# GpSimd joins the two probability maps, VectorE scales the attention outputs

**Profile.** How to read it: one execution, slowest core, us unless ns; L and a number is a source line. 1 busy time by engine, 2 the same in 40 slices (tenths; PEclk the granted TensorE clock), 3 DMA queues, 4 the chain that set the end, 5 groups by cost and what they waited for, 6 DMA issues and landing times.

```text
span 3213.3 us, 44460 instructions
## 1 busy us (share of the span) xinstructions
PE 3038.5 (95%) x18057; PEld 2849.7 (89%) x18057; DVE 1302.8 (41%) x1626; ACT 703.6 (22%) x1210; POOL 956.5 (30%) x509
## 2 busy tenths in 40 slices
PE   6999898989999999998999978888989999999998
PEld 6989887979999999997999745666979999999998
DVE  4221175153333333336332467844153333333335
ACT  4110263140000000003111077734140000000003
POOL 2333101333333333332333322101333333333331
PEclk8999799999999999999999989989999999999999
DMA  4122313101111111111222320066101111111111
GB/s 155 46 70 74 92 40 118 54 27 47 39 46 39 39 46 39 46 39 33 92 62 76 112 75 28 1 223 216 53 27 46 39 46 39 39 46 39 46 39 66
DMA packets 217554, 200.93 MB, mean 63 GB/s; under 512 B 8369, under 2 KB 175694, under 8 KB 216930
## 3 DMA queue, kind: packets, MB, share of 16 engines
q1 hardware_dynamic: 182114, 147.93, 14.7%
q10 hardware_dynamic: 35328, 51.45, 4.6%
HBM read 166.30 MB, written 33.06 MB: 62 GB/s over the span
## 4 chain that ended last, share of the span: by engine, by line
PE 84%; DVE 8%; ACT 3%; issue 2%; ACTq 1%; DVEq 1%; POOLq 1%; DMA 1%; POOL 0%; SPq 0%
PE PS L1769 22%; PE PS L1773 22%; PE PS L1775 22%; PE PS L1905 2%; PE PS L1902 2%; PE PS L1906 2%; PE PS L1196 1%; DVE XLO L2345 1%; PE PS L1150 1%; DVE F L2352 1%; DVE F L2356 1%; DVE P L1416 1%; PE PS L1230 1%; POOLq L1704 1%; PE PS L1180 1%
## 5 line engine op out<-in xcount | busy, mean ns | idle before, releaser
L1703 POOL TENSOR_TENSOR WHI<-WRAW,ZERO 128x1024 fp32r<-128x1024 f32 x197 | 376.5, 1911 | 1788.2 <-PE PS L1769 1597.8
L1769 PE MATMUL PS<-XHI,WHI 128*128 128x384 f32 x3288 | 756.4, 337 | 24.2 <-DVE XLO L2330 17.4
L1773 PE MATMUL PS<-XLO,WHI 128*128 128x384 f32 x3288 | 749.6, 335 | 0.0
L1775 PE MATMUL PS<-XHI,WLO 128*128 128x384 f32 x3288 | 749.1, 335 | 0.0
L1769 PEld LDWEIGHTS PS<-XHI,WHI 128*128 128x128 f32 x3288 | 585.5, 189 | 44.8 <-issue 19.7
L1773 PEld LDWEIGHTS PS<-XLO,WHI 128*128 128x128 f32 x3288 | 589.3, 189 | 0.0
L1775 PEld LDWEIGHTS PS<-XHI,WLO 128*128 128x128 f32 x3288 | 588.3, 188 | 0.0
L1705 POOL TENSOR_TENSOR WLO<-WRAW,WHI 128x1024 fp32r<-128x1024 f32 x197 | 492.2, 2498 | 28.0
L2462 DVE TENSOR_TENSOR F<-F,PS 128x1152 f32<-128x1152 f32 x175 | 237.0, 1354 | 276.6 <-PE PS L1775 276.6
L2193 ACT ACTIVATE HHI<-HF 128x1152 fp32r<-128x1152 f32 x44 | 51.5, 1171 | 989.4 <-DVEq L2437 989.4
L1769 PE MATMUL PS<-HHI,WHI 128*128 128x384 f32 x1056 | 244.0, 339 | 5.3 <-DVE HLO L2439 5.3
(11 more groups left out here) (318 smaller groups left out, 2903.8 us busy)
## 6 DMA issues: line engine op xcount, KB each, us to landing
WRAW<-in_ffn_w_in_dram SPq DMA_DIRECT2D x88, 512.0 KB, 3.8
WRAW<-in_ffn_w_out_dram SPq DMA_DIRECT2D x44, 512.0 KB, 3.6
KC<-in_cache_k_dram SPq DMA_DIRECT2D x16, 1024.0 KB, 9.3
VC<-in_cache_v_dram SPq DMA_DIRECT2D x16, 1024.0 KB, 6.6
WRAW<-in_mlstm_w_in_dram SPq DMA_DIRECT2D x24, 512.0 KB, 3.9
xs_scratch<-F ACTq DMA_DIRECT2D x2, 4608.0 KB, 13.1
F<-xs_scratch ACTq DMA_DIRECT2D x2, 4608.0 KB, 13.8
WRAW<-in_kv_w_dram SPq DMA_DIRECT2D x16, 512.0 KB, 3.8
```

The costliest lines, as they stand in the source:

```text
L1703: pool.tensor_tensor(WHI[par][:, :, :], WRAW[par][:, :, :], bc(bc(ZERO[:, 0], KT), P), ALU.add)
L1769: mm = pe.matmul(out[:, c, :], wh, rhs_hi[:, chunk(c)], start=first, stop=False)
L1773: pe.matmul(out[:, c, :], wh, rhs_lo[:, chunk(c)], start=False, stop=False)
L1775: mm = pe.matmul(out[:, c, :], wl, rhs_hi[:, chunk(c)], start=False, stop=last)
```

**Timings so far.**

| what | before |
|---|---|
| time, median of 3 runs (lowest to highest) | 3215.76 us (3213.03 to 3233.37) |
| time of the profiled execution | 3215.13 us |
| span of the profiled execution | 3213.3 us |
| PE busy over the span | 3038.5 us (95%) |
| DVE busy | 1302.8 us (41%) |
| ACT busy | 703.6 us (22%) |
| POOL busy | 956.5 us (30%) |
| stretch 1851 to 2108 us (the 64 items): PE, DVE, ACT, POOL busy | 212.21, 187.30, 193.81, 54.57 us |

**Computes.**

```python
s = jnp.einsum('bqhjd,bkhjd->bhjqk', q, k_all).astype(jnp.float32) * (DA_DH ** -0.5)
bias = rel_bias.astype(jnp.float32)[_t5_bucket(k_pos[None, :] - q_pos[:, None])]
bias = bias.transpose(2, 0, 1)[None, :, None]
mask = (k_pos[None, :] // CHUNK) <= (q_pos[:, None] // CHUNK)
p = jax.nn.softmax(jnp.where(mask, s + bias, -jnp.inf), axis=-1)
a = p[:, :, 0] - lam * p[:, :, 1]
o = jnp.einsum('bhqk,bkhe->bqhe', a.astype(v_all.dtype), v_all)
...
o = _rmsnorm(o, g_head) * (1.0 - lam_init)
```

**Modification.**

`combine` becomes two GpSimd instructions, a product of the second map with the ratio (a column broadcast over the row) and an addition into the first. VectorE keeps the reciprocals and the ratio, and signals it. Each maximum of the second map waits until the join of two items before has been done. GpSimd copies a bias row two items ahead, before the join. It keeps the root (`root`); VectorE takes the mean of the squares (`mean_squares`) and scales the outputs (`normed`).

```diff
--- before.py
+++ after.py
@@ -977,6 +977,8 @@
         a_m = [sem(f"a_m{j}") for j in range(2)]
         a_e = [sem(f"a_e{j}") for j in range(2)]
         a_c = sem("a_c")
+        a_ratio = sem("a_ratio")
+        a_ms = sem("a_ms")
         a_pt = sem("a_pt")
         a_ptb = sem("a_ptb")
         a_cp = sem("a_cp")
@@ -1102,27 +1104,32 @@
                     pool.wait_ge(a_m[1], n - 1)
                 pool.tensor_copy(BROW[n % 2][:, SEQ - NEAR:], BIAS[:, n % DH, :]).then_inc(bias_row, 1)
 
-            def normed(i):
-                pool.wait_ge(a_ev, DH * (i + 1))
-
-                pool.tensor_scalar(MSQ[:, :], SSQ[:, i % 2, :], 1.0 / P, EPS, ALU.mult, ALU.add)
+            def combine(n):
+                w = (n // DH + 1) * P
+                p0, p1 = P0[n % 3], P1[n % 2]
+                pool.wait_ge(a_ratio, n + 1)
+                pool.tensor_tensor(p1[:, 0:w], p1[:, 0:w], bc(stat(n, 10), w), ALU.mult)
                 pool.drain()
+                pool.tensor_tensor(p0[:, 0:w], p0[:, 0:w], p1[:, 0:w], ALU.add).then_inc(a_c, 1)
+
+            def root(i):
+                pool.wait_ge(a_ms, i + 1)
                 pool.tensor_tensor(RSTD[:, i % 2, :], MSQ[:, :], HALF[:, :], ALU.pow).then_inc(a_rstd, 1)
-                pool.drain()
-                o = F1[:, :, tile(i)]
-                pool.tensor_tensor(o, o, bc(RSTD[:, i % 2, :], P), ALU.mult).then_inc(a_on, 1)
-                pool.drain()
 
             pool.wait_ge(group_ready, G0["out_a"])
             for j in range(2):
                 pool.memset(BROW[j][:, 0:SEQ - NEAR], 0.0)
             pool.drain()
             pool.wait_ge(lam_dve, 1)
+            bias_row_of(0)
+            bias_row_of(1)
             for n in range(NI):
-                bias_row_of(n)
-                if n % DH == 4 and n > DH:
-                    normed(n // DH - 1)
-            normed(NQ - 1)
+                if n + 2 < NI:
+                    bias_row_of(n + 2)
+                if n % DH == 3 and n > DH:
+                    root(n // DH - 1)
+                combine(n)
+            root(NQ - 1)
 
         def attention_pe(pe):
             pe.wait_ge(group_free[G0["out_a"] % 2], G0["out_a"] // 2 + 1)
@@ -1413,6 +1420,8 @@
                 if n >= 3 and j == 0:
                     dve.wait_ge(a_pt, n - 2)
                     dve.wait_ge(a_ptb, wides(n - 3))
+                if n >= 2 and j == 1:
+                    dve.wait_ge(a_c, n - 1)
                 dve.tensor_tensor_reduce(probs(n, j)[:, 0:w], sflat(n, j, w), BROW[n % 2][:, SEQ - w:], -1.0, 3e38, ALU.add, ALU.min, stat(n, 4 + j))
                 dve.drain().then_inc(a_m[j], 1)
 
@@ -1425,10 +1434,18 @@
                     dve.wait_ge(a_ev, n - 3)
                 dve.reciprocal(stat(n, 8, 2), stat(n, 6, 2))
                 dve.drain()
-                dve.scalar_tensor_tensor(stat(n, 10), stat(n, 6), stat(n, 9), LAM[:, 5:6], ALU.mult, ALU.mult)
-                dve.drain()
-                p0, p1 = P0[n % 3], P1[n % 2]
-                dve.scalar_tensor_tensor(p0[:, 0:w], p1[:, 0:w], stat(n, 10), p0[:, 0:w], ALU.mult, ALU.add).then_inc(a_c, 1)
+                dve.scalar_tensor_tensor(stat(n, 10), stat(n, 6), stat(n, 9), LAM[:, 5:6], ALU.mult, ALU.mult).then_inc(a_ratio, 1)
+
+            def mean_squares(i):
+                dve.wait_ge(a_ev, DH * (i + 1))
+                if i:
+                    dve.wait_ge(a_rstd, i)
+                dve.tensor_scalar(MSQ[:, :], SSQ[:, i % 2, :], 1.0 / P, EPS, ALU.mult, ALU.add).then_inc(a_ms, 1)
+
+            def normed(i):
+                dve.wait_ge(a_rstd, i + 1)
+                o = F1[:, :, tile(i)]
+                dve.tensor_tensor(o, o, bc(RSTD[:, i % 2, :], P), ALU.mult).then_inc(a_on, 1)
 
             def out_half(c):
                 i, half = c // 2, c % 2
@@ -1440,10 +1457,16 @@
                     maximum(n, 0)
                 if 1 <= n <= NI and out_turn(n - 1) is not None:
                     out_half(out_turn(n - 1))
+                if n < NI and n % DH == 4 and n > DH:
+                    normed(n // DH - 1)
                 if n < NI:
                     maximum(n, 1)
                 if 1 <= n <= NI:
                     combine(n - 1)
+                if n < NI and n % DH == 3 and n > DH:
+                    mean_squares(n // DH - 1)
+            mean_squares(NQ - 1)
+            normed(NQ - 1)
             out_half(2 * NQ - 2)
             out_half(2 * NQ - 1)
 
```

**Estimate beforehand.** TensorE's matmuls were taken to bound the whole kernel, and a loop over two heads the attention over the prompt. Longer joins plus 54 us, payback minus 11, scaling about even: plus 43 us, 3259 us, range 3232 to 3285 us.

**Outcome.** Change in run time: +2.3%.

| what | before | after |
|---|---|---|
| time, median (lowest to highest) | 3216.55 us (3213.03 to 3233.37) | 3293.34 us (3285.35 to 3310.76) |
| ratio after to before, 95% interval | | 1.0226 (1.0189 to 1.0264) |
| span of the profiled execution | 3213.3 us | 3288.9 us |
| from the end of the first join to the end of the last | 243.3 us | 319.4 us |

The change makes the kernel slower by 77 us, 2.3%. The span grew by 75.6 us, and the stretch of the 64 joins by 76.1 us: all of the loss lies there.

What follows compares the result with a forecast made beforehand.

Steps and rivals of the forecast that it cites:

- The join's term: Attention over the prompt: two GpSimd passes replace one VectorE pass, 1.5 us per head at 1024 keys, 54 us over 64 heads.
- a loop over two heads through TensorE: Attention: transposes, values, scores, two maxima and join, 10.74 us per two heads at 1024 keys, said to grow by 3.0 us.
- The loop that sets the ordinary interval: Attention: GpSimd's passes, second maximum and ratio, tied by the second map's two buffers, about 6.3 us per head, no relief.
- First step that failed: Scaling of the attention outputs: moving it from GpSimd, 1.94 us eight times, to VectorE was called about even.
- Second step that failed: Attention at narrow widths: ScalarE paces part of the heads and VectorE's freed time pays back a little, minus 11 us.
- The strongest way to the other side: Attention: ScalarE hides most longer join to five key tiles, passes near 1.6 us; plus 12 us, 3228 us; within-1% chance 0.24.

**Why the prediction was wrong.**

The forecast was 3259 us, slower by 43 us, with a range up to 3285; measured were 3293 us, slower by 77. The direction held, and so did the mechanism, a longer join inside a loop; the sum fell short by 34 us, because two of its terms failed. "The stretch" below is the time from the end of the first join to the end of the last, 243.3 us before and 319.4 after. "The ordinary interval" is the usual time from one join to the next, 6.55 us at 1024 keys after the change.

**The main cause.** The join of the two probability maps, 64 times in a loop with maximum, ratio and transposes, went from one VectorE instruction (0.35 us at 128 keys, 1.29 at 1024) to two GpSimd passes (0.85 and 4.24 us). With the join alone put back on VectorE and all else of the change kept, the kernel took 3225.3 us instead of 3293.3: 68 of the 77 us are the join. The joins together became about 118 us longer (163 us of passes and 9 of drains for 54 us of VectorE), of which 68 us, 58%, show in the time; with the product pass left out, 83 us less join gave 48 us, again 58%. What hides the rest was not measured.

**The join's term held in its sum, in part by luck.** One step put the join into a loop over two heads through TensorE and forecast 3.0 us per two heads at 1024 keys, 54 us in all before deductions. The stretch grew by 76.1 us, and by 55.6 without what the seven heads behind a root have over the ordinary interval. But the term was too large at wide blocks and too small at narrow ones: at 1024 and 896 keys the blocks grew by 10.8 and 8.9 us so counted, where 12.0 and 10.5 were forecast, and at 256, 384 and 512 keys by 4.0, 5.4 and 8.1, where 3.0, 4.5 and 6.0 were forecast. Its scaling with the width does not fit either: the join became 3.1 us longer at 1024 keys and 0.64 at 128, where an eighth would be 0.39. The passes were estimated at 4.1 us, with 0.2 beside them for the drain and the signal, and took 4.24 with a drain of 0.14.

**The loop that sets the ordinary interval was another.** After the change a join sets free the buffer of the next second maximum, this maximum is followed by the ratio, and the ratio by the next join: 6.55 us per head at 1024 keys. The prediction had priced this loop at about 6.3 us, 12.6 for two heads, and the one through TensorE at 13.7, so it put the wrong one first. With a third buffer for the second map this loop opened, and ordinary heads at 1024 keys followed at 12.5 us for two; yet the kernel took 3294.0 us, no better, with 4.1 us off the stretch. Five of the eight heads of a block gained 21.6 us over the blocks, and the heads two behind a root, whose scores TensorE makes only behind the late join, lost 16.4. With the third buffer, the scaling put later and the ratio ahead of the maximum, the time fell to 3246.4 us with the same two passes.

**First step that failed: that moving the scaling of the outputs from GpSimd to VectorE is about even.** It compared 1.94 us on one engine with a like time on the other, and not the places; the root, which stays on GpSimd and now stands ahead of a join, is not in the sum at all. Before, root and scaling ran on GpSimd, which had only bias rows to copy beside them. After, in seven blocks a bias row of 0.40, the root of 1.65 and the scaling of 1.23 us stand one after another between a join and the next maximum, and the interval is 2.93 us over the ordinary one, 20.5 us in all. With the scaling put behind the ratio, 15.3 us of the stretch went. By itself the moved scaling is cheap (with the join back on VectorE all that was left of the change cost 7.3 us); it is dear because the join now waits in the same queue behind the root. The 20.5 us and the 68 us of the join overlap, since putting the join back also shortens these seven heads, likewise by 15.3 us. What the scaling left on GpSimd, among the joins there, would have cost was not run.

**Second step that failed: minus 11 us, because "at narrow widths ScalarE paces part of the heads" and VectorE's freed time pays a little back.** The narrow blocks grew by more than their share of the 54 us, as the numbers above show, so the deduction has no counterpart. Steps of ScalarE in the chain before were no sign of room for a longer join; why they gave none was not measured.

The two failed steps are 20.5 and 11 us, together some 31 of the 34 us between forecast and measurement. The strongest way to the other side, that most of the longer join hides up to five tiles of keys and that a pass takes nearer 1.6 us, did not occur: it rested on the second step, and the passes took 1.89 and 2.35 us.

**What to carry to other kernels.**

An instruction between two engines in a loop of semaphores is priced by its length on the loop (here 58% of the added length showed in the time), not by how free the engine is that takes it: GpSimd was 21% busy in this stretch before, and moving 54 us of VectorE's work there cost 68 us. Before moving work, write down what stands ahead of it and behind it in each queue; a small item that was harmless in an idle queue (a root of 1.65 us) delayed the join at seven heads once both shared that queue. Opening one of two loops of like length can bring nothing in the sum (here 4.1 us of 319.4); look for the element that both contain, and for the head at which the gain is lost again.

**What the runs showed of the hardware.**

GpSimd and VectorE stretched each other where VectorE read two tiles of SBUF. Before the change a ratio of one column per row took 1.21 us instead of 0.22 while GpSimd scaled, both ending together, and one join at 768 keys took 2.76 us instead of 1.02 (the kernel before, in order of time):

```profile
2069.79 1.90 POOL L1113 TENSOR_TENSOR F<-F,RSTD 128x1024 f32<-128x1024 f32 x1 [0.16 <-issue]
...
2070.49 1.21 DVE L1428 SCALAR_TENSOR_TENSOR ST<-ST,LAM 128x1 f32<-128x1 f32 x1
```

In the other direction, with the scaling put behind the ratio, a GpSimd product took 2.81 us instead of 1.89 beside VectorE's scaling, and at five other heads the scaling itself took 1.6 to 2.5 us instead of 1.23. The maxima, which read PSUM and one tile of SBUF, took 1.22 us with GpSimd busy or idle.

TensorE's granted clock fell around a long wait. With the third buffer, a stretch before such a wait, the wait, the work right behind it and what came next (columns: us; PE, PEld, DVE, ACT and POOL busy; granted clock; DMA share and GB/s):

```profile
2149.00:2157.00 8.00, 6.30 (x40) 3.72 (x36) 3.77 (x6) 3.83 (x10) 5.05 (x4) 1.00 0.00 0
2157.00:2161.70 4.70, 0.10 (x2) 0.00 (x0) 4.07 (x7) 2.10 (x6) 4.20 (x3) 0.74 0.00 0
2161.70:2166.30 4.60, 4.51 (x22) 4.52 (x23) 0.05 (x1) 2.96 (x5) 4.46 (x4) 0.52 0.02 4
2166.30:2172.00 5.70, 4.35 (x29) 2.74 (x28) 3.11 (x5) 2.93 (x7) 0.47 (x2) 1.00 0.01 1
```

In 4.7 us with 0.10 us of work the granted clock fell to 0.74 on average, and over the next 4.6 us it was 0.52, near the lower level (1.2 of 2.4 GHz); 16 value products took 3.59 us where 1.95 is usual. Then it was 1.00 again. Over the whole stretch of the joins the mean granted clock was 0.94 before, 0.87 after the change and 0.92 with the join back on VectorE. How much of the 77 us this is was not measured by itself.

Of two GpSimd passes, the product with a broadcast column took 1.89 us at 1024 columns and the sum of two full operands 2.35. VectorE's join took 1.29 us for both. The Trainium skill's "GPSIMD Engine Reference", section 3.1, gives a two-operand sum on GpSimd 1.96 times VectorE's time, at 2048 columns of fp32. No run here has such a sum on VectorE; the single sum on GpSimd is 1.8 times the whole join of VectorE.
